# Four down projections of a two-layer decoder step with seven block products per pair of output chunks in place of eight

## The chip, the cores and the metric

One core of one Trainium2 chip. The metric is the device time of one launch in microseconds (us). Engines: PE is TensorE (PEld its weight loads), DVE is VectorE, ACT is ScalarE, POOL is GpSimd, SP is SyncE, which here only issues DMAs.

## What is computed

One inference step of a two-layer trunk for 512 prompt tokens and 8 x 4 sample tokens, 544 columns in all, width 1024, in float32. Each layer mixes (attention with a short convolution in layer 0, a gated MLP in layer 1) and then has the part that matters here:

```python
h = modulate(rms_norm(x, norm_g[layer, 1]), sh2, sc2)
x = x + g2[:, None, :] * (jnp.square(jax.nn.relu(h @ w_ff1[layer])) @ w_ff2[layer])
```

`w_ff1` is 1024 x 4096, `w_ff2` 4096 x 1024. The last step is an RMS norm of `x`.

## The kernel before

**Tiles.** Activations stand transposed: channels on the 128 partitions, the 544 tokens as columns. `x` is 8 chunks of 128 x 544. A *unit* gives one chunk of 128 output channels: 8 contraction chunks k, each in three products (w_hi with the high part of the activation, w_hi with its low part, w_lo with the high part; a float32 value is held as a sum of two fp32r values) and two halves of `T0W` = 272 columns, so 48 matmuls into the two banks of `G[t % 2]`. Units are numbered t = 0 to 191. The page counts the last 16 as parts of another size (L2051).

**Weights.** SP loads panels of 256 output columns (1 MB) into `raw[:, p % 2]` in `load_panel`; panel p waits until `lo_done` says that the units of panel p - 2 are split. For each unit ACT copies 128 x 1024 of the panel to `w_hi` (`split_hi`, L624) and DVE writes the residue, panel less w_hi, to `w_lo` (`split_lo`, L1013), three units ahead (`LA`), in four slots.

**The feed-forward part** (`ff`, on each engine) has four blocks b of 8 units up and 8 units down, over 1024 of the 4096 hidden channels each. Up: ACT takes relu of the banks into `rel`, DVE multiplies it with the banks (the square), and the result goes to `hid`, high and low part (`step_relu`, L644, L646, L1027, L1031). Down: unit s adds hid times w_ff2 to x chunk s, scaled by a gate (`step_resid`, L1043, L1046, L1050). In layer 0 each up unit is preceded on PE by an `ada_chunk` (L1669), 8 matmuls with a 1 MB block of `w_ada` that POOL loads (`load_ada`, L434) once the chunk two before it was used.

**Order.** Each engine's program is written out by hand and runs in order; semaphores join them: `unit_done` (PE), `psum_free` (the bank is read), `hi_done`, `lo_done`, `raw_in`. Blocks 1 and 2 of each layer are one loop on every engine (`Fori(1, 3)`). In this phase POOL does nothing but issue the ada loads.

## Time and profile before

| what | value |
|---|---|
| median of 3 runs | 1365.6 us (1364.85 to 1367.06) |
| profiled execution, span from first to last instruction | 1365.3 us (of this execution no other time is given) |
| instructions | 26614 |
| PE busy | 1336.1 us, 98% |
| DVE busy | 656.9 us, 48% |
| ACT busy | 466.5 us, 34% |
| POOL busy | 195.0 us, 14% |
| mean granted TensorE clock | 0.994 of 2.4 GHz |

Busy shares are of the span. A busy PE is one whose matmuls are in flight; they overlap, so the mean duration of one is longer than the distance to the next.

### The profile page before, as it was taken

The page shows a single profiled execution, that of the slowest core. Times are in us where ns is not written, and L with a number is a line of the kernel's source. Part 1 is how long each engine was busy: PE and PEld are TensorE (multiplying, and loading weights), DVE is VectorE, ACT ScalarE, POOL GpSimd, SP SyncE. Part 2 cuts the span into 40 slices and gives each one's busy share as a digit, 9 for nine tenths or more (in the row PEclk, how much of TensorE's full clock was granted, in tenths as well). Part 3 has the DMA queues.
Part 4 walks back from the last instruction along what each step waited for, and adds up shares of the span by engine and source line. Part 5 has one row for each costly group of instructions (what it writes and reads, how often), then busy time and mean ns, then how long its engine had stood idle before and what let it go on. Part 6 is the DMA issues. An engine that isn't in the chain of part 4 may idle for free.

```text
span 1365.3 us, 26614 instructions
## 1 busy us (share of the span) xinstructions
PE 1336.1 (98%) x10622; PEld 1248.6 (91%) x10622; DVE 656.9 (48%) x1203; ACT 466.5 (34%) x776; POOL 195.0 (14%) x270
## 2 busy tenths in 40 slices
PE   8899999898999999999999999999999999999997
PEld 6789877787888988988999999999999999999997
...
PEclk9999999998999999999999999999999999999999
...
GB/s 338 369 253 246 231 299 235 71 63 173 200 215 155 157 192 207 93 166 187 123 67 88 94 93 62 66 67 94 88 72 130 72 85 91 92 92 93 65 152 97
DMA packets 128813, 195.70 MB, mean 143 GB/s; under 512 B 5884, under 2 KB 104713, under 8 KB 125652
## 3 DMA queue, kind: packets, MB, share of 16 engines
...
q8 instruction: 61, 1.00, 0.3%
...
HBM read 189.82 MB, written 4.62 MB: 142 GB/s over the span
## 4 chain that ended last, share of the span: by engine, by line
PE 92%; DVE 2%; DMA 2%; issue 2%; ACT 1%; POOL 0%; POOLq 0%; DVEq 0%; SPq 0%; ACTq 0%
PE gemm L1634 76%; PE gemm L2051 3%; PE gemm L1789 2%; PE aux_ps L1669 2%; DMA ada_w<-in_w_ada 1%; PE stat_ps L1801 1%; PE aux_ps L1837 1%; PE stat_ps L1738 1%; PE stat_ps L1979 1%; ACT P L833 1%; DMA v_third<-in_cache_v 1%; PE aux_ps L1719 1%; PE gemm L1938 1%; DVE P L1396 0%; PE aux_ps L1777 0%
## 5 line engine op out<-in xcount | busy, mean ns | idle before, releaser
L1634 PE MATMUL gemm<-h_split,w_hi 128*128 128x272 f32 (+1 forms) x3328 | 569.8, 293 | 4.1 <-DVE w_lo L1013 1.8
L1634 PEld LDWEIGHTS gemm<-h_split,w_hi 128*128 128x128 f32 x3328 | 471.0, 189 | 43.2 <-issue 37.9
L1634 PE MATMUL gemm<-h_split,w_lo 128*128 128x272 f32 (+1 forms) x1664 | 346.8, 290 | 0.0
L1634 PE MATMUL gemm<-hid_split,w_hi 128*128 128x272 f32 x2048 | 340.9, 288 | 0.0
L624 ACT ACTIVATE w_hi<-raw_panels 128x1024 fp32r<-128x1024 f32 x192 | 202.1, 1053 | 307.5 <-PE gemm L1634 304.8
L1634 PEld LDWEIGHTS gemm<-hid_split,w_hi 128*128 128x128 f32 x2048 | 289.5, 188 | 0.0
L1013 DVE TENSOR_TENSOR w_lo<-raw_panels,w_hi 128x1024 fp32r<-128x1024 f32 x192 | 234.5, 1223 | 95.6 <-ACT w_hi L624 94.2
L1634 PEld LDWEIGHTS gemm<-h_split,w_lo 128*128 128x128 f32 x1664 | 263.2, 189 | 0.0
L1634 PE MATMUL gemm<-hid_split,w_lo 128*128 128x272 f32 x1024 | 211.6, 288 | 0.0
L1634 PEld LDWEIGHTS gemm<-hid_split,w_lo 128*128 128x128 f32 x1024 | 160.5, 188 | 0.0
L1027 DVE SCALAR_TENSOR_TENSOR ffv<-gemm,rel 128x544 f32<-128x544 f32 x48 | 34.8, 725 | 174.2 <-ACT rel L644 174.2
L1043 DVE TENSOR_TENSOR rtmp<-gemm,adaT 128x32 f32<-128x32 f32 x72 | 13.8, 191 | 191.8 <-PE gemm L1634 191.8
L644 ACT ACTIVATE rel<-gemm 128x544 f32<-128x544 f32 x48 | 30.0, 625 | 204.1 <-PE gemm L1634 204.1
L443 POOL TENSOR_TENSOR ssq<-ssq,sq 128x544 f32<-128x544 f32 x18 | 38.1, 2116 | 225.7 <-ACT sq L663 225.4
L1046 DVE SCALAR_TENSOR_TENSOR x_resid<-gemm,adaT,x_resid 128x512 f32<-128x512 f32 (+1 forms) x72 | 53.8, 747 | 0.0
L2051 PE MATMUL gemm<-hid_split,w_hi 128*128 128x256 f32 (+1 forms) x256 | 50.1, 293 | 0.1
L637 ACT ACTIVATE ab<-gemm 128x544 f32<-128x544 f32 x24 | 15.0, 624 | 80.6 <-PE gemm L1634 80.6
L434 POOL DMA_DIRECT2D ada_w<-in_w_ada x24 | 12.9, 536 | 207.2 <-PE aux_ps L1669 206.2
L1031 DVE TENSOR_TENSOR hid_split<-ffv,hid_split 128x544 f32 (+1 forms) x48 | 34.8, 726 | 11.6 <-ACT hid_split L646 11.1
L2051 PEld LDWEIGHTS gemm<-hid_split,w_hi 128*128 128x128 f32 x256 | 39.9, 188 | 0.4 <-DVE hid_split L1031 0.3
L1255 DVE COPY kT_pages<-gemm 128x512 f32<-128x512 f32 x32 | 22.1, 692 | 36.3 <-PE gemm L1789 35.8
L1789 PE MATMUL gemm<-ident,kv_ring 128*128 128x128 f32 x256 | 37.4, 274 | 0.0
...
## 6 DMA issues: line engine op xcount, KB each, us to landing
raw_panels<-in_w_ff SPq DMA_DIRECT2D x68, 1024.0 KB, 5.5
ada_w<-in_w_ada POOLq DMA_DIRECT2D x36, 1024.0 KB, 5.3
...
raw_panels<-in_w_in_ab SPq DMA_DIRECT2D x12, 1024.0 KB, 10.5
...
raw_panels<-in_w_in_c SPq DMA_DIRECT2D x8, 1024.0 KB, 5.7
...
```

The costliest lines, as they stand in the source:

```text
L443: nc.gpsimd.tensor_tensor(ssq[:, :], ssq[:, :], sq[:, m % 2, :], ALU.add).then_inc(s["acc"], 1)
L624: A(w_hi[:, s, :, :], raw[:, (s // 2) % 2, :, 128 * (s % 2):128 * (s % 2) + 128], ACT.Copy).then_inc(hi_done, 1)
L644: A(rel[:, s % 2, :], gall[s % 2], ACT.Relu).then_inc(relu_r, 1)
L1013: V.tensor_tensor(w_lo[:, s, :, :], raw[:, (s // 2) % 2, :, 128 * (s % 2):128 * (s % 2) + 128], w_hi[:, s, :, :].bitcast(f32), ALU.subtrac ...
L1027: V.scalar_tensor_tensor(ffv[:, :], gall[s % 2], 0.0, rel[:, s % 2, :], ALU.max, ALU.mult).then_inc(psum_free, 1)
L1031: V.tensor_tensor(hid[:, ds(m, 1), 1, :], ffv[:, :].unsqueeze(1), hid[:, ds(m, 1), 0, :].bitcast(f32), ALU.subtract).then_inc(hid_rdy, 1)
L1046: V.scalar_tensor_tensor(xp, gp[s % 2], adaT[:, ds(gate + m, 1), 0:1].rearrange("p a r -> p (a r)"), xp, ALU.mult, ALU.add).then_inc(res_t ...
L1255: V.tensor_copy(kT[:, :, b, 128 * pg:128 * pg + 128], KTB[1].rearrange("p (r n) -> p r n", r=4)).then_inc(kt_dve, 1)
L1634: ins = mm(G[slot][:, 512 - T0W * (1 - half):512 + (T0W + rows) * half], w[:, s, k, :], rhs(k, part, T0W * half, T0W + rows * half), start ...
L1669: ins = mm(AP[32 * j:32 * j + 32, :], cT[:, k, :], ada_w[:, k % 2, 512 * j:512 * j + 512], start=(k == 0), stop=(k == KC - 1))
L1789: ins = tr(KTB[n % 2][:, 128 * pr:128 * pr + 128], kv_ring[:, pos % 8, 128 * pr:128 * pr + 128], ident[:, :])
L2051: ins = mm(last_rows(t % 2, ps), w[:, t % 4, k, :], hid[:, k, part, cols], start=(k == 0 and w is w_hi and part == 0), stop=(k == KC - 1 a ...
```

## The change

Blocks 1 and 2 of both layers, `FAST`, are built anew; blocks 0 and 3 stay. The down projection takes output chunks in four pairs j. The pair's weights are four quarters q(odd, m) of one panel (even or odd contraction chunks, first or second output chunk), and the hidden activations four quarters too (even or odd chunks, left or right 272 columns). In place of eight quarter products there are seven (Winograd's form of Strassen's scheme). A *product* is 12 matmuls: 4 contraction chunks, three high and low terms. In the order of PE's loop, k = 0 to 6 in the code and products 1 to 7 here:

| product | weight form | hidden form | bank |
|---|---|---|---|
| 1 | quarter | hid_b1 (even, left) | SB0 |
| 2 | w_sum 0 | hid_t1 (sum) | SB5 |
| 3 | w_sum 1 | hid_t2 (sum) | SB1, on a copy of product 1 |
| 4 | quarter | hid_b2 left (odd) | SB0, on product 1 |
| 5 | w_sum 2 | hid_t3 (sum) | SB1, on |
| 6 | w_sum 3 | hid_b2 right | SB5, on product 2 |
| 7 | quarter | hid_t4 (sum) | SB1, on |

SB0 and SB5 are the banks of G[0], SB1 alternates between those of G[1]. **POOL** makes the four weight sums (`weight_sums`, 512 wide) and four hidden sums per two hidden chunks (`hid_sums`, 272 wide). **ACT** copies product 1 from SB0 into SB1 (`seed`), product 2 to `p_cp` (`keep_p5`), SB1 after product 3 to `p_cp` (`keep_u2`), and makes the high parts of all seven forms (`form_hi`) and of the hidden forms. **DVE** makes the low parts, the residues (`form_lo`, `hid_rest`), and adds to x: `add_c11` from SB0, `sum_c22` (SB1 and p_cp, before product 7) and `add_c22`, `sum_c12` (SB5 and p_cp, which frees the bank for the next pair) and `add_c12`, `add_c21`, `add_samples`. The sums and forms of pair j + 1 are made during pair j; those of pair 0 during the up phase, its sums after hidden chunk 3. Constants and small tiles are moved to make room for `hid_t4`, semaphores of the attention part are used again, and the loops over blocks 1 and 2 are written out.

```diff
+        FAST = (1, 2)
+        SB0, SB5 = G[0][:, 512 - T0W:512], G[0][:, 512:512 + T0W]
+        SB1 = [G[1][:, 512 - T0W:512], G[1][:, 512:512 + T0W]]
+        HID_FORM = [(hid_b1, 0, 1), (hid_t1, 0, 2), (hid_t2, 0, 4), (hid_b2, 0, 3), (hid_t3, 0, 6), (hid_b2, T0W, 3), (None, 0, 5)]
...
+        W_RAW = {0: (0, 0), 3: (1, 0), 6: (1, 1)}
+        W_SUM = {1: 0, 2: 1, 4: 2, 5: 3}
...
+            def weight_sums(B, j, t):
+
+                G_, p = 4 * B + j, t // 2
+                pool.wait_ge(raw_in[p % 2], 16 * (p // 2 + 1))
+                if G_:
+                    pool.wait_ge(lo_form, LO_FORM0 + 5 * (G_ - 1) + 2)
+                nc.gpsimd.tensor_tensor(w_sum[:, 0, :, :], w_quarter(raw, p, 0, 1), w_quarter(raw, p, 1, 1),
+                                        ALU.add).then_inc(ws_add, 1)
+                pool.wait_ge(ws_add, WS_ADD0 + 4 * G_ + 1)
+                if G_:
+                    pool.wait_ge(lo_form, LO_FORM0 + 5 * (G_ - 1) + 3)
+                nc.gpsimd.tensor_tensor(w_sum[:, 1, :, :], w_sum[:, 0, :, :], w_quarter(raw, p, 0, 0),
+                                        ALU.add).then_inc(ws_add, 1)
+                if G_:
+                    pool.wait_ge(lo_form, LO_FORM0 + 5 * G_)
+                nc.gpsimd.tensor_tensor(w_sum[:, 2, :, :], w_quarter(raw, p, 0, 0), w_quarter(raw, p, 0, 1),
+                                        ALU.add).then_inc(ws_add, 1)
+                pool.wait_ge(ws_add, WS_ADD0 + 4 * G_ + 2)
+                if G_:
+                    pool.wait_ge(lo_done, PAIR_T[G_ - 1] + 1)
+                nc.gpsimd.tensor_tensor(w_sum[:, 3, :, :], w_sum[:, 1, :, :], w_quarter(raw, p, 1, 0),
+                                        ALU.add).then_inc(ws_add, 1)
...
+            def fast_block(layer, b):
+
+                B, T = fast_ix(layer, b), (T_FF1 if layer else T_FF0) + 16 * b
+                for s in range(8):
+                    if layer == 0 and 34 + 8 * (b - 1) + s < 48:
+                        load_second(34 + 8 * (b - 1) + s)
+                    hid_sums(B, s // 2, T + s, s % 2)
+                    if s == 3:
+                        weight_sums(B, 0, T + 8)
+                for j in range(1, 4):
+                    weight_sums(B, j, T + 8 + 2 * j)
...
+                A(w_part(w_hi, k), src, ACT.Copy).then_inc(hi_form if k < 5 else hi_done, 1)
...
+                def seed(j):
+                    n, t = 4 * B + j, PAIR_T[4 * B + j]
+                    act.wait_ge(prod, PROD0 + 5 * n + 1)
+                    act.wait_ge(psum_free, t if j > 1 else PAIR_T[4 * B] + 2)
+                    A(SB1[j % 2], SB0, ACT.Copy).then_inc(bank_cp, 1)
...
+                def keep_p5(j):
+                    n = 4 * B + j
...
+                    A(p_cp[:, 0, :], SB5, ACT.Copy).then_inc(bank_cp, 1)
...
+                def keep_u2(j):
+                    n, t = 4 * B + j, PAIR_T[4 * B + j]
+                    act.wait_ge(prod, PROD0 + 5 * n + 3)
+                    act.wait_ge(psum_free, t + 1)
+                    A(p_cp[:, 1, :], SB1[j % 2], ACT.Copy).then_inc(bank_cp, 1)
...
+                seed(0)
+                hid_t2_hi(4 * B + 3, 3)
+                keep_p5(0)
+                hid_t4_hi(4 * B + 3, 3)
+                form_hi(B, 0, 6)
+                keep_u2(0)
+                hid_t3_hi(4 * B + 3, 3)
+                for k in range(7):
+                    form_hi(B, 1, k)
+                for j in range(1, 3):
+                    seed(j)
+                    form_hi(B, j + 1, 0)
+                    keep_p5(j)
+                    form_hi(B, j + 1, 1)
+                    keep_u2(j)
+                    for k in range(2, 7):
+                        form_hi(B, j + 1, k)
+                u, n = PAIR_T[4 * B] + 8, 4 * B + 3
+                seed(3)
+                keep_p5(3)
+                split_next(u)
+                keep_u2(3)
+                act.wait_ge(prod, PROD0 + 5 * n + 4)
+                split_next(u + 1)
+                split_next(u + 2)
...
 
+            def form_lo(B, j, k):
+
+                n, t = 4 * B + j, PAIR_T[4 * B + j]
+                p = t // 2
+                if k < 5:
+                    dve.wait_ge(hi_form, HI_FORM0 + 5 * n + k + 1)
+                else:
+                    dve.wait_ge(hi_done, t + k - 4)
+                src = w_quarter(raw, p, *W_RAW[k]) if k in W_RAW else w_sum[:, W_SUM[k], :, :]
+                V.tensor_tensor(w_part(w_lo, k), src, w_part(w_hi, k).bitcast(f32),
+                                ALU.subtract).then_inc(lo_form if k < 5 else lo_done, 1)
...
+                def add_c11(j):
+                    n, t, m = place_at(j)
+                    dve.wait_ge(prod, PROD0 + 5 * n + 4)
+                    dve.wait_ge(comb, COMB0 + 6 * n)
+                    dve.wait_ge(psum_free, t + 2)
+                    V.scalar_tensor_tensor(x[:, m, 0:T0W], SB0, gate_pm[:, m, 0:1], x[:, m, 0:T0W],
+                                           ALU.mult, ALU.add).then_inc(comb, 1)
+
+                def sum_c22(j):
+                    n, t, m = place_at(j)
+                    dve.wait_ge(prod, PROD0 + 5 * n + 5)
+                    dve.wait_ge(bank_cp, BANK_CP0 + 3 * n + 2)
+                    V.tensor_tensor(c_sum[:, 1, :], SB1[j % 2], p_cp[:, 0, :], ALU.add).then_inc(comb, 1)
...
+                def sum_c12(j):
+                    n, t, m = place_at(j)
+                    dve.wait_ge(unit_done, UD0 + t + 1)
+                    dve.wait_ge(bank_cp, BANK_CP0 + 3 * n + 3)
+                    V.tensor_tensor(c_sum[:, 0, :], SB5, p_cp[:, 1, :], ALU.add).then_inc(psum_free, 1)
...
+                hid_t2_lo(4 * B + 3, 3)
+                hid_t4_lo(4 * B + 3, 3)
+                form_lo(B, 0, 6)
+                hid_t3_lo(4 * B + 3, 3)
+                add_c11(0)
+                if layer == 0:
+                    ada_turn(3 + b)
+                form_lo(B, 1, 0)
+                form_lo(B, 1, 1)
+                sum_c22(0)
+                form_lo(B, 1, 2)
+                add_c22(0)
+                form_lo(B, 1, 3)
+                sum_c12(0)
+                form_lo(B, 1, 4)
+                add_c12(0)
+                add_c21(0)
+                form_lo(B, 1, 5)
+                add_samples(0)
+                form_lo(B, 1, 6)
+                for j in range(1, 3):
+                    for k in range(3):
+                        form_lo(B, j + 1, k)
+                    add_c11(j)
+                    form_lo(B, j + 1, 3)
+                    sum_c22(j)
+                    form_lo(B, j + 1, 4)
+                    add_c22(j)
+                    sum_c12(j)
+                    form_lo(B, j + 1, 5)
+                    add_c12(j)
+                    add_c21(j)
+                    form_lo(B, j + 1, 6)
+                    add_samples(j)
+                split_next(u)
+                add_c11(3)
+                sum_c22(3)
+                split_next(u + 1)
+                add_c22(3)
+                sum_c12(3)
+                split_next(u + 2)
+                add_c12(3)
+                add_c21(3)
+                add_samples(3)
...
+            def fast_down(B):
+
+                for j in range(4):
+                    n, t = 4 * B + j, PAIR_T[4 * B + j]
+                    for k, bank in enumerate((SB0, SB5, SB1[j % 2], SB0, SB1[j % 2], SB5, SB1[j % 2])):
+                        if k < 5:
+                            pe.wait_ge(lo_form, LO_FORM0 + 5 * n + k + 1)
+                        else:
+                            pe.wait_ge(lo_done, t + k - 4)
+                        if k < 2:
+                            pe.wait_ge(psum_free, t + 1)
+                        if k == 0 and j:
+                            pe.wait_ge(comb, COMB0 + 6 * (n - 1) + 1)
+                        if k == 2:
+                            pe.wait_ge(bank_cp, BANK_CP0 + 3 * n + 1)
+                        if k == 4:
+                            pe.wait_ge(bank_cp, BANK_CP0 + 3 * n + 3)
+                        if k == 6:
+                            pe.wait_ge(comb, COMB0 + 6 * n + 2)
+                        buf, c0, ready = HID_FORM[k]
+                        for i in range(4):
+                            if j == 0:
+                                pe.wait_ge(hid_lo, HID_LO0 + 6 * (4 * B + i) + ready)
+                            for w, part in ((w_hi, 0), (w_hi, 1), (w_lo, 0)):
+                                rows = hid_t4[i][:, part, :] if buf is None else buf[:, i, part, c0:c0 + T0W]
+                                ins = mm(bank, w_part(w, k)[:, i, :], rows, start=(k < 2 and i == 0 and w is w_hi and part == 0),
+                                         stop=(k > 2 and k != 4 and i == 3 and w is w_lo), skip_group_check=True)
+                        ins.then_inc(prod if k < 5 else unit_done, 1)
...
-                with pe.Fori(1, 3) as b:
+                for b in FAST:
                     up_ada(b) if layer == 0 else up(b)
-                    down(b)
+                    fast_down(fast_ix(layer, b))
```

How the change moves the instructions, at two places. First DVE at the start of a down projection, one unit before (two rows of loop control at its head), in layer 0:

```order
L1013 TENSOR_TENSOR w_lo<-raw_panels,w_hi 128x1024
L1041 REGISTER_ALU
L1043 ISA
L1043 TENSOR_TENSOR rtmp<-gemm,adaT 128x32
L1046 ISA
L1046 SCALAR_TENSOR_TENSOR x_resid<-gemm,adaT,x_resid 128x512
L1048 ISA
L1050 ISA
L1050 TENSOR_TENSOR x_resid<-x_resid,rtmp 128x32
```

and now, from the last hidden sums of the up phase on (hid_t_136, _146 and _137 are t2, t4 and t3; L1659 is `form_lo`, L1718 `add_c11`, L1725 `sum_c22`, L1730 `add_c22`):

```order
L1666 SCALAR_TENSOR_TENSOR hid_t_136<-t_sum,hid_t_136 128x272
L1669 TENSOR_TENSOR hid_t_146<-t_sum_142,hid_t_146 128x272
L1659 TENSOR_TENSOR w_lo<-raw_panels,w_hi 128x512
L1669 TENSOR_TENSOR hid_t_137<-t_sum,hid_t_137 128x272
L1718 SCALAR_TENSOR_TENSOR x_resid<-gemm,gate_pm,x_resid 128x272
L1271 TENSOR_TENSOR adaT<-aux_ps,vec 128x4x9 x4
L1659 TENSOR_TENSOR w_lo<-raw_panels,w_hi 128x512
L1659 TENSOR_TENSOR w_lo<-w_sum,w_hi 128x512
L1725 TENSOR_TENSOR c_sum<-gemm,p_cp 128x272
L1659 TENSOR_TENSOR w_lo<-w_sum,w_hi 128x512
L1730 SCALAR_TENSOR_TENSOR x_resid<-c_sum,gate_pm,x_resid 128x240
L1659 TENSOR_TENSOR w_lo<-raw_panels,w_hi 128x512
```

Between the first hidden residue and the addition before product 7 there now stand the residue of form 7, t3, an addition, the ada copies and two residues of the next pair. Second, POOL in the up phase of layer 0, before, its loop:

```order
L592 UNCONDITIONAL_BRANCH
L592 ISA
L434 ISA
L434 DMA ada_w<-in_w_ada 128x2048
L434 ISA
L434 DMA ada_w<-in_w_ada 128x2048
L592 REGISTER_ALU
L592 COMPARE_AND_BRANCH
```

and now, from unit 2 to unit 4 (L671 to L680 are the hidden sums, L646 to L660 the weight sums of pair 0):

```order
L479 DMA ada_w<-in_w_ada 128x2048
L676 TENSOR_TENSOR t_sum<-h_act,t_sum 128x272
L678 TENSOR_TENSOR t_sum_140<-t_sum,h_act 128x272
L680 TENSOR_TENSOR t_sum<-h_act 128x272
L646 TENSOR_TENSOR w_sum<-raw_panels 128x512
L651 TENSOR_TENSOR w_sum<-w_sum,raw_panels 128x512
L655 TENSOR_TENSOR w_sum<-raw_panels 128x512
L660 TENSOR_TENSOR w_sum<-w_sum,raw_panels 128x512
L479 DMA ada_w<-in_w_ada 128x2048
L671 TENSOR_TENSOR t_sum<-h_act 128x272
```

The ada load that belongs to unit 4 stands behind the hidden sums and the four weight sums.

## Rows read from the trace of the kernel before

**Rows 1.** the page, busy shares; PEclk the granted clock by slices
```profile
PE 1336.1 (98%) x10622; PEld 1248.6 (91%) x10622; DVE 656.9 (48%) x1203; ACT 466.5 (34%) x776; POOL 195.0 (14%) x270
...
PEclk9999999998999999999999999999999999999999
```

**Rows 2.** chain of waits, down projection and up phase (start us, us, what)
```profile
549.81 42.19 PE gemm L1634 x336
...
500.11 1.00 PE aux_ps L1669 x8
501.10 6.25 PE gemm L1634 x48
```

**Rows 3.** busy time by window, one down projection (count in brackets)
```profile
core 0: us, PE busy (x) PEld busy (x) DVE busy (x) ACT busy (x) POOL busy (x), PEclk, DMA share, GB/s
...
543.78:591.90 48.12, 48.12 (x386) 48.12 (x385) 18.40 (x35) 9.52 (x10) 0.00 (x0) 1.00 0.29 88
```

**Rows 4.** groups by form on ACT: busy us, mean ns | idle before
```profile
L624 ACT ACTIVATE w_hi<-raw_panels 128x1024 fp32r<-128x1024 f32 x192 | 202.1, 1053 | 307.5 <-PE gemm L1634 304.8 <-PE gemm L2051 2.8
L674 ACT ACTIVATE h_split<-uu 128x544 fp32r<-128x544 f32 x24 | 15.9, 661 | 2.0 <-DVE uu L1104 1.8
L902 ACT ACTIVATE y_tok<-aux_ps 128x256 f32<-128x256 f32 x8 | 3.0, 373 | 3.5 <-PE aux_ps L2035 3.5
L827 ACT ACTIVATE v_tok<-stat_ps 128x512 f32<-128x512 f32 x2 | 1.1, 596 | 0.1
L909 ACT ACTIVATE fin_junk<-aux_ps 128x128 f32<-128x128 f32 x16 | 4.1, 265 | 0.0
```

**Rows 5.** the same on DVE
```profile
L1013 DVE TENSOR_TENSOR w_lo<-raw_panels,w_hi 128x1024 fp32r<-128x1024 f32 x192 | 234.5, 1223 | 95.6 <-ACT w_hi L624 94.2 <-issue 0.7
L1082 DVE TENSOR_TENSOR h_split<-hf,h_split 128x544 fp32r<-128x544 f32 x24 | 17.4, 724 | 14.4 <-ACT h_split L725 14.4
L1445 DVE SCALAR_TENSOR_TENSOR x_resid<-gemm,adaT,x_resid 128x256 f32<-128x256 f32 x8 | 3.9, 483 | 4.7 <-PE gemm L2051 4.7
```

**Rows 6.** the same on POOL
```profile
L546 POOL TENSOR_TENSOR u_pad<-ab 128x512 f32<-128x512 f32 x4 | 5.1, 1287 | 0.0
L548 POOL TENSOR_TENSOR u_smp<-ab 128x32 f32<-128x32 f32 x4 | 1.0, 254 | 0.0
L558 POOL TENSOR_TENSOR ab<-acc_cv,t_cv 128x544 f32<-128x544 f32 x4 | 5.5, 1386 | 0.3
```

**Rows 7.** timelines of DVE and POOL where they meet (start us, us)
```profile
307.01 1.22 DVE L1013 TENSOR_TENSOR w_lo<-raw_panels,w_hi 128x1024 fp32r<-128x1024 f32 x1
...
307.11 2.31 POOL L570 TENSOR_TENSOR ab<-ab 128x544 f32<-128x544 f32 x1 [10.78 <-ACT ab L637]
...
342.08 1.21 DVE L1013 TENSOR_TENSOR w_lo<-raw_panels,w_hi 128x1024 fp32r<-128x1024 f32 x1
343.22 1.88 DVE L1110 TENSOR_TENSOR h_split<-uu,h_split 128x544 fp32r<-128x544 f32 x1
...
342.25 2.27 POOL L443 TENSOR_TENSOR ssq<-ssq,sq 128x544 f32<-128x544 f32 x1
```

**Rows 8.** timelines of both, the DVE operation reading PSUM
```profile
247.44 1.57 POOL L552 TENSOR_SCALAR t_cv<-u_pad,vec 128x512 f32<-128x512 f32 x1
...
247.51 0.42 DVE L1383 CUSTOM_DVE_ANT_0 P<-gemm,dist_h 128x256 f32<-128x256 f32 x1 [1.37 <-PE gemm L1938]
```

**Rows 9.** DMA issues: count, KB each, median us from issue to landing
```profile
raw_panels<-in_w_ff SPq DMA_DIRECT2D x68, 1024.0 KB, 5.5
ada_w<-in_w_ada POOLq DMA_DIRECT2D x36, 1024.0 KB, 5.3
```

**Rows 10.** windows before the second projection of layer 0, and the longest PE wait there
```profile
305.00:314.70 9.70, 6.26 (x48) 4.43 (x46) 4.97 (x11) 8.03 (x16) 3.08 (x2) 1.00 0.41 125
314.70:321.60 6.90, 5.95 (x26) 5.98 (x27) 6.62 (x11) 3.07 (x6) 1.06 (x2) 0.51 0.36 135
...
PE gemm L1634 <- DVE mix_lo L1429: 3.1, 1, 3.1
```

268 lines of the change are left out of this document (217 added, 51 removed).

## The prediction, made before the change was run

> **What bounds the kernel now.** I read the busy shares first: the reader is to see TensorE (PE) busy for 98% of the span, at the full granted clock of 2.4 GHz in all slices but the first [rows 1]. So only fewer PE instructions, or more PE idle time, can move the time. Next the chain of waits over one down projection: it is one unbroken piece of 336 matmuls in 42.19 us, 0.1256 us each, with no other engine in it [rows 2]. A unit of 48 is 6.03 us, eight units 48.2 us. Then the windows: in such a projection VectorE (DVE) is busy 18.4 of 48.1 us, ScalarE (ACT) 9.5, GpSimd (POOL) 0 [rows 3]. By shares there is room on all three for more work.
>
> **The change part by part.**
>
> *Removed products.* Each fast pair of output chunks takes seven products of 12 matmuls with 272 columns, 84, where two units took 96. The columns of each are as before. Four pairs in four blocks: 16 x 12 = 192 fewer matmuls, 192 x 0.1256 = **-24.1 us**. A block of four pairs would take 42.2 us, a pair 10.55. What is left out is all on the path.
>
> *Added on ACT.* Per pair seven 512-wide copies instead of two of 1024. The trace has 1.053 us for 1024 and 0.661 for 544 [rows 4]; on that line 512 is 0.64. Three bank copies of 272 columns are new. No row shows a copy from PSUM to PSUM; between 0.265 us (128 columns) and 0.60 (512), the nearest is 0.373 for 256 columns, so 0.40 [rows 4]. In all 7 x 0.64 + 3 x 0.40 = 5.7 of 10.55 us. The first copy (seed) can start at 1.7 us of a pair, when product 1 is through, and PE wants it at 3.0; the third is wanted 1.5 us after it can start. Both ends of the copy's price fit, so I cost them at nothing; what covers them is the product between, 1.51 us.
>
> *Added on DVE.* Seven residues of 512 (0.69 each, between 0.724 for 544 and 1.223 for 1024 [rows 5]: 0.727 less 32 x 1.04 ns), four operations on banks and two on sums at 0.42 to 0.50 (0.483 for 256 columns), two small ones of 0.2: 8.1 us per pair, about 7 where one starts 0.08 before the other ends. Beside a PE of 10.55 us this fits alone.
>
> *Added on POOL.* Four 512-wide sums per pair. The trace has the same form at 1.287 us and 32 columns at 0.254, so 272 is 0.77 [rows 6]. Per pair 5.2 us, and the last chunk's three hidden sums are 2.3.
>
> *The two together.* This decides. In [rows 7] a POOL operation started at 307.11, 0.10 after a residue, and took 2.31 us, while such a one takes 1.39 on its own [rows 6]: it stood until about 308.04, so the residue held it up for some 1.05 of its 1.22 us. At 343.22 a DVE residue took 1.88 us instead of 0.73, behind a POOL sum that ended at 344.52, and that sum (2.27 instead of some 1.4) had itself stood behind the w_lo of 342.08. So two SBUF inputs on DVE and a POOL operation exclude each other, and the one that stands waiting goes next, ahead of what follows on the other's queue. Against that, a DVE operation with one input in PSUM took its 0.42 us beside a running POOL operation [rows 8]. Of a pair's DVE work 7 x 0.69, two additions of 0.46 and the small ones have two SBUF inputs, 6.2 us, and POOL adds 5.2: 11.4 us of a thing that one at a time may use, in 10.55 us of PE. I take a 512 residue to hold it 0.55 us, a 272 one 0.30, a 512 sum 1.15, a 272 sum 0.63 (durations less 0.14, the lead with which the waiting one began at 344.38).
>
> *The first pair of a block*, from the end of the last up unit. ACT's relu and DVE's square are through at 1.6. POOL's three hidden sums alternate with DVE's residues: through at 2.4, 3.65, 4.6. Weight sum 0 for pair 1 holds 4.75 to 5.9, the residue of form 7 comes 5.9 to 6.4, weight sum 1 6.4 to 7.6, and only then the residue of t3, at 8.0. PE wants it at 7.2, for the last quarter of product 5: wait 0.8. Sum 2 holds 7.9 to 9.0, a form's residue to 9.6, sum 3 to 10.7, the next residue to 11.2, and behind it in DVE's order stands the addition of bank copy and SB1, done at 11.6; PE could have begun product 7 at 9.9: wait 1.7. Residue, addition, the next panel's sum 0 (12.4 to 13.55), residue, and the addition that frees SB5 is done at 14.45; PE ended the pair at 13.15: wait 1.3. Together 3.8 to 3.9 us, four times: **+15.5**.
>
> *Pairs 1 to 3.* A panel's slot is now free only when form 7's residue is done, some 5 us into a pair; it lands 5.5 us later [rows 9]. So POOL's sums fall behind DVE's two urgent additions, and DVE, which waits for ACT and for products in the first 5 us of a pair, catches up there. I find the additions 0.2 to 0.5 us ahead of PE in pairs 1 and 2: nothing, but thin. Pair 3 has no sums: nothing.
>
> *The ada loads.* In layer 0 POOL now issues load 34+s after hidden sums, and that of s = 4 after the four weight sums of s = 3. From the start of unit 4: 1.5 for relu and square, 2.9 for three sums and a residue between, then 4 x 1.29 and some 0.5 of waiting is 10.1; landing takes 5.3 [rows 9], 15.4. PE wants it after two units of 7.25 us (6.25 and 1.00 [rows 2]), at 14.5: 0.9 us late, in two blocks: **+2**. If POOL waits nowhere it is 0.4, if behind every residue 2 each.
>
> *Waits on PE.* Products have up to four semaphores each. The piece of 48 after an ada chunk took 6.25 instead of 6.03 [rows 2]: at most 0.22 per pair, at least 0; I take a quarter, 16 x 0.06: **+1**. Unrolled loops and moved tiles: nothing, by the unbroken piece of [rows 2].
>
> *The clock.* The new waits of 0.8, 1.7 and 1.3 us come in one pair. In the trace PE was busy 6.26 of 9.70 us up to 314.70, waits of up to 3.1 us among them, and the granted clock then stood at 0.51, the level of 1.2 GHz, for 6.9 us, in which 26 matmuls took 5.95 us [rows 10]. The first pair would be busy 10.55 of 14.4 us, with no single wait as long, and I cost the clock at nothing. The Trainium skill ("TensorE: Matmul & The Clock Gate", "A second HAM failure mode: psum-queue depth-cycling") has a kernel that cycled through PSUM banks, idled briefly between groups of matmuls, and whose clock went up and down for it; this kernel's groups do so now too, and by that rule the time would be rival 4's, 1373.
>
> Sum: 1365.3 - 24.1 + 15.5 + 2 + 1 = 1359.7, against the profiled execution's span; the median of the runs is 0.3 above it. Forecast **1360**.
>
> **The rivals.**
>
> 1. *The additions cover everything* (POOL and DVE get along). For it: shares of 18 and 0 in 48 us. Against: [rows 7]. Time: 1365.3 - 24.1 + 3 = 1344.
>
> 2. *DVE keeps the turn* where it has the next instruction ready. For it: of two ready at the same time the in-order engine is quicker by a semaphore. Against: the DVE row at 343.22 came right behind w_lo and still lost to POOL. In the first pair t3's residue would be in time and only the addition that frees SB5 late, behind form 3 and its sum, about 1.7 us. 1365.3 - 24.1 + 6.8 + 3 = 1351.
>
> 3. *Slower: the middle pairs do not keep pace.* Mechanism: sums land before DVE's additions in pairs 1 and 2 too, so DVE runs without a gap, 7 us of its own and 5.2 behind POOL, 12.1 us per pair where PE needs 10.55. Place: the addition of SB1 and p_cp before product 7, and the one that frees SB5. For it: my slack there is 0.2 to 0.5 us, and a panel that lands in 4.5 uses it up. Against: DVE's idle first 5 us. Price 1.5 us for each of eight pairs: +12, 1371.7. It decides from 0.7 us per pair, where the gain of 5.6 is gone.
>
> 4. *The clock falls in each block* after the first pair's waits. For it: [rows 10]. Against: shorter waits, and a whole up phase without one in front. 26 matmuls at 5.95 instead of 26 x 0.1256 = 3.27 us: 2.7 and up to 3.4 us a fall, four times: 1373.
>
> **How the numbers follow.** Forecast 0.46 (1354 to 1366), rival 1 0.13, rival 2 0.18, rival 3 0.18, rival 4 0.05. About 0.2% (2.7 us) is what a measurement of this kernel can tell from no change: faster is below 1362.9, slower above 1368.3. Of the forecast's 0.46 some 0.33 lie below 1362.9 and 0.13 within; rivals 1 and 2 are faster; of rival 3 some 0.13 are slower and 0.05 within; rival 4 is slower. Faster 0.64, same 0.18, slower 0.18. The range leaves out the far side of rival 1 and the worst of rival 3: 1345 to 1371. The forecast alone has 1354 to 1366.
>
> **What would show it.** Right: 192 fewer matmuls in the projections; the first pair of each of the four blocks at 14 to 15 us and the others near 10.6; PE's idle time in the first pair ended by the DVE addition into c_sum, with POOL's w_sum rows and DVE's w_lo rows lengthened where they meet (w_sum means well over 1.3 us, w_lo 512 over 0.7); one PE wait of about 1 us for the ada load before unit 6. Wrong: w_sum and w_lo rows at their own durations (rival 1); idle before all pairs alike (rival 3); a granted clock of 0.5 inside a projection (rival 4). Matmuls of 272 columns further apart than 0.126 us without a wait would make the first term wrong.

## The result and the profile after

| | before | changed |
|---|---|---|
| median of 5 runs, us | 1364.93 (1364.81 to 1367.06) | 1376.03 (1370.6 to 1378.41) |
| ratio, 95% interval | | 1.0075 (1.0055 to 1.0094) |
| profiled execution, time | not given | 1370.6 |
| profiled execution, span | 1365.3 | 1368.5 |
| mean granted clock, profiled execution | 0.994 | 0.993 |

The change makes the kernel 0.75% slower. 1360 was predicted, within 1345 to 1371. The changed kernel's five executions also lie 8 us apart where the five of the one before lie 2 apart (in a larger sample that one spreads too: 23 executions beside the last experiments lay between 1363.8 and 1371.6), and its profiled execution is its fastest. The other four have mean granted clocks of 0.989 to 0.992.

The removed products are there: 10430 matmuls instead of 10622 [rows 1]. TensorE's busy time fell by 19.5 us and its share from 98 to 96%, so the gain went into idle time. From the page's busy shares:

```profile
PE 1316.6 (96%) x10430; PEld 1224.6 (89%) x10430; DVE 790.1 (58%) x1383; ACT 533.4 (39%) x968; POOL 355.0 (26%) x398
```

PE's waits by who ended them (us in total, times, longest us; L2447 is the line of the new products, L1659 `form_lo`, L2036 the ada chunk; the rows of the attention part are left out). The view counts idle time from the end of the last matmul; over its usual distance of 0.1256 us the next matmul comes 0.16 us later than that, and where the text gives one wait of the new products it is this, 0.16 longer:

```profile
PE gemm L2447 <- DVE w_lo L1659: 8.3, 4, 2.4
PE gemm L2447 <- issue: 8.2, 6, 1.7
PE aux_ps L2036 <- DMA ada_w<-in_w_ada: 3.5, 3, 1.3
...
PE gemm L2447 <- DVE hid_t L1669: 2.5, 4, 0.8
```

Four times each: DVE's residue of t3 holds up product 5 (2.5 us in all), and a residue of a weight form, with what follows it, holds up the start of pair 1 (8.3). The wait before product 7, 1.8 us each time, carries the name "issue"; in the timeline below the addition `sum_c22` into c_sum is done at 1120.70 and TensorE loads weights again at 1120.77. Between pairs 1, 2 and 3 there is little, as forecast.

The operations by form, on DVE and then on POOL (busy us, mean ns | idle before):

```profile
L1659 DVE TENSOR_TENSOR w_lo<-w_sum,w_hi 128x512 fp32r<-128x512 f32 x64 | 53.8, 850 | 4.7 <-ACT w_hi L771 4.1
L1659 DVE TENSOR_TENSOR w_lo<-raw_panels,w_hi 128x512 fp32r<-128x512 f32 x48 | 51.2, 1073 | 0.6
```
```profile
L660 POOL TENSOR_TENSOR w_sum<-w_sum,raw_panels 128x512 f32<-128x512 f32 x16 | 25.7, 1607 | 6.3 <-DVE w_lo L1659 6.3
L646 POOL TENSOR_TENSOR w_sum<-raw_panels 128x512 f32<-128x512 f32 x16 | 23.0, 1438 | 22.7 <-DMA raw_panels<-in_w_ff 22.7
L680 POOL TENSOR_TENSOR t_sum<-h_act 128x272 f32<-128x272 f32 x16 | 22.9, 1428 | 0.0
```

Both are lengthened where they meet: the residue stands at 850 and 1073 ns instead of the forecast's 690 (724 to 734 in the two runs without POOL's sums below), the sums of 512 at 1438 to 1607 instead of 1287, the last hidden sum of 272 at 1428 instead of the 770 worked out from [rows 6]. The timeline of DVE and POOL in the first pair of a block of layer 1 (start us, us; in brackets idle time before and what ended it; all rows of DVE and POOL from 1113.44 to 1124.34 but the addition L1718, and two of PEld, which show when TensorE goes on) gives the order:

```profile
1113.44 1.52 POOL L646 TENSOR_TENSOR w_sum<-raw_panels 128x512 f32<-128x512 f32 x1
...
1113.70 1.81 DVE L1659 TENSOR_TENSOR w_lo<-raw_panels,w_hi 128x512 fp32r<-128x512 f32 x1
...
1115.04 1.61 POOL L651 TENSOR_TENSOR w_sum<-w_sum,raw_panels 128x512 f32<-128x512 f32 x1
...
1115.44 1.51 DVE L1669 TENSOR_TENSOR hid_t<-t_sum,hid_t 128x272 fp32r<-128x272 f32 x1
...
1116.61 1.51 POOL L655 TENSOR_TENSOR w_sum<-raw_panels 128x512 f32<-128x512 f32 x1
...
1117.00 0.30 PEld L2447 LDWEIGHTS gemm<-hid_t,w_hi 128*128 128x128 f32 x2 [1.06 <-DVE hid_t L1669]
...
1117.28 1.39 DVE L1659 TENSOR_TENSOR w_lo<-raw_panels,w_hi 128x512 fp32r<-128x512 f32 x1
...
1118.07 1.73 POOL L660 TENSOR_TENSOR w_sum<-w_sum,raw_panels 128x512 f32<-128x512 f32 x1
...
1118.59 1.76 DVE L1659 TENSOR_TENSOR w_lo<-w_sum,w_hi 128x512 fp32r<-128x512 f32 x1
...
1120.27 0.43 DVE L1725 TENSOR_TENSOR c_sum<-gemm,p_cp 128x272 f32<-128x272 f32 x1
...
1120.62 0.68 DVE L1659 TENSOR_TENSOR w_lo<-w_sum,w_hi 128x512 fp32r<-128x512 f32 x1
...
1120.77 0.30 PEld L2447 LDWEIGHTS gemm<-hid_t,w_hi 128*128 128x128 f32 x2 [1.85 <-issue]
1120.91 1.56 POOL L646 TENSOR_TENSOR w_sum<-raw_panels 128x512 f32<-128x512 f32 x1 [1.11 <-DMA raw_panels<-in_w_ff]
...
1121.22 1.51 DVE L1730 SCALAR_TENSOR_TENSOR x_resid<-c_sum,gate_pm,x_resid 128x240 f32<-128x240 f32 x1
...
1122.55 1.31 POOL L651 TENSOR_TENSOR w_sum<-w_sum,raw_panels 128x512 f32<-128x512 f32 x1
1122.66 1.75 DVE L1659 TENSOR_TENSOR w_lo<-raw_panels,w_hi 128x512 fp32r<-128x512 f32 x1
1124.34 0.43 DVE L1737 TENSOR_TENSOR c_sum<-gemm,p_cp 128x272 f32<-128x272 f32 x1
```

Read the rows as one turn each. A POOL sum that starts at 1113.44 pushes the residue beside it to end at 1115.51; that one pushes the sum of 1115.04; that sum pushes t3 to 1116.95, and TensorE loads the weights at 1117.00. The additions into c_sum, with one input in PSUM, take 0.43 us whatever POOL does; they are late only because of what stands before them. The next panel lands at 1120.9, 12.0 us into the block and 0.4 sooner than I had reckoned, and its sums put themselves before L1730 and before one more residue: this makes the third wait the longest, 2.5 us, until the addition at 1124.34.

The clock is the second thing. The same block, up to where the granted clock falls, the fall, and what follows (us, busy us and count of PE, PEld, DVE, ACT, POOL, then PEclk):

```profile
1108.90:1125.30 16.40, 11.57 (x89) 10.98 (x88) 14.64 (x16) 8.19 (x16) 11.98 (x9) 1.00 0.19 64
1125.30:1128.70 3.40, 3.40 (x17) 3.40 (x16) 3.40 (x8) 0.92 (x2) 2.02 (x2) 0.50 0.02 5
1128.70:1140.00 11.30, 10.56 (x84) 10.37 (x84) 9.83 (x13) 4.72 (x10) 6.28 (x5) 1.00 0.28 93
```

TensorE had been busy 11.57 of 16.40 us; 0.4 us after the third wait the granted clock went to 0.50, the level of 1.2 GHz, for 3.4 us. It did so in both blocks of layer 1 of this execution and in neither of layer 0. The four blocks took 46.5, 47.2, 50.0 and 50.2 us (from the first matmul of a block to the last), 193.9 together, where the 48.1 of [rows 3] make 192.5. So of the gain nothing is left even in the fastest execution. The waits for ada are 3.5 us, of which 2.7 lie in the two changed up phases (1.34 at 529.3 and at 635.5) and the rest, at 361.7, outside them; the kernel before had 0.5 us of such waits.

The pair behind a fall (pair 1) takes 13.0 to 13.1 us in place of 10.6. The slowed matmuls are some 1.5 of the 2.4 to 2.5 more. The rest, 0.9 to 1.0, is a wait before pair 2, shown by the timeline of DVE and POOL there:

```profile
1134.12 1.32 POOL L646 TENSOR_TENSOR w_sum<-raw_panels 128x512 f32<-128x512 f32 x1 [4.25 <-DMA raw_panels<-in_w_ff]
1134.16 0.44 DVE L1725 TENSOR_TENSOR c_sum<-gemm,p_cp 128x272 f32<-128x272 f32 x1
1134.82 1.17 DVE L1659 TENSOR_TENSOR w_lo<-w_sum,w_hi 128x512 fp32r<-128x512 f32 x1 [0.22 <-ACT w_hi L771]
1135.52 1.63 POOL L651 TENSOR_TENSOR w_sum<-w_sum,raw_panels 128x512 f32<-128x512 f32 x1
1135.91 1.50 DVE L1730 SCALAR_TENSOR_TENSOR x_resid<-c_sum,gate_pm,x_resid 128x240 f32<-128x240 f32 x1
...
1137.33 0.43 DVE L1737 TENSOR_TENSOR c_sum<-gemm,p_cp 128x272 f32<-128x272 f32 x1
```

The panel lands as soon as in a block without a fall (25.2 us into the block in both), the products end later, and the sums now stand before the additions: the thin 0.2 to 0.5 us by which I had let them pass is used up, in one pair.

### The profile page after: what moved, and what is told of

Same layout as the page of the kernel before. It is cut to its first block, busy times and chain, and to the rows that moved or that the text cites. A ratio compares the mean times of both kernels' runs of the same rounds, so it can differ in the third digit from the quotient of the medians.

```text
span 1368.5 us, 26251 instructions
## 1 busy us (share of the span) xinstructions
PE 1316.6 (96%) x10430; PEld 1224.6 (89%) x10430; DVE 790.1 (58%) x1383; ACT 533.4 (39%) x968; POOL 355.0 (26%) x398
## 4 chain that ended last, share of the span: by engine, by line
PE 49%; DVE 3%; issue 1%; ACT 0%; DMA 0%; POOL 0%; DVEq 0%; POOLq 0%; ACTq 0%
PE gemm L2001 36%; PE gemm L2447 7%; PE gemm L2418 3%; DVE w_lo L1659 1%; DMA ada_w<-in_w_ada 0%; DVE x_resid L1730 0%; PE aux_ps L2530 0%; DVE hid_t L1669 0%; PE stat_ps L2530 0%; PE aux_ps L2521 0%; POOL t_sum L678 0%; PE aux_ps L2036 0%; PE stat_ps L2402 0%; PE aux_ps L2402 0%; PE stat_ps L2067 0%
## 5 line engine op out<-in xcount | busy, mean ns | idle before, releaser
L2001 PE MATMUL gemm<-hid_split,w_hi 128*128 128x272 f32 x1024 | 170.6, 288 | 0.0
L2001 PEld LDWEIGHTS gemm<-hid_split,w_hi 128*128 128x128 f32 x1024 | 144.7, 188 | 0.0
L2447 PE MATMUL gemm<-hid_t,w_hi 128*128 128x272 f32 x512 | 100.1, 292 | 9.2 <-issue 6.6
L2001 PE MATMUL gemm<-hid_split,w_lo 128*128 128x272 f32 x512 | 105.8, 288 | 0.0
L2447 PEld LDWEIGHTS gemm<-hid_t,w_hi 128*128 128x128 f32 x512 | 81.6, 192 | 11.1 <-issue 7.6
L2447 PE MATMUL gemm<-hid_b,w_hi 128*128 128x272 f32 x384 | 75.6, 292 | 9.9 <-DVE w_lo L1659 8.3
L2001 PEld LDWEIGHTS gemm<-hid_split,w_lo 128*128 128x128 f32 x512 | 80.3, 188 | 0.0
L2447 PE MATMUL gemm<-hid_t,w_lo 128*128 128x272 f32 x256 | 74.4, 291 | 0.0
L2447 PEld LDWEIGHTS gemm<-hid_b,w_hi 128*128 128x128 f32 x384 | 61.0, 191 | 11.1 <-DVE w_lo L1659 9.1
L1659 DVE TENSOR_TENSOR w_lo<-w_sum,w_hi 128x512 fp32r<-128x512 f32 x64 | 53.8, 850 | 4.7 <-ACT w_hi L771 4.1
L2447 PE MATMUL gemm<-hid_b,w_lo 128*128 128x272 f32 x192 | 55.9, 291 | 0.0
L1659 DVE TENSOR_TENSOR w_lo<-raw_panels,w_hi 128x512 fp32r<-128x512 f32 x48 | 51.2, 1073 | 0.6
```

The lines of the kernel that those rows point to most:

```text
L1659: V.tensor_tensor(w_part(w_lo, k), src, w_part(w_hi, k).bitcast(f32), ALU.subtract).then_inc(lo_form if k < 5 else lo_done, 1)
L2001: ins = mm(G[slot][:, 512 - T0W * (1 - half):512 + (T0W + rows) * half], w[:, s, k, :], rhs(k, part, T0W * half, T0W + rows * half), start ...
L2447: ins = mm(bank, w_part(w, k)[:, i, :], rows, start=(k < 2 and i == 0 and w is w_hi and part == 0), stop=(k > 2 and k != 4 and i == 3 and ...
```

## The experiments

After the result there were two theories. Mine: the exclusive turn makes first-pair waits, larger than reckoned; those waits pull the clock down, and both add up. The rival: something else in the change costs (semaphores, unrolled loops, copies), and the clock falls for another reason. All experiments start from the changed kernel; "blocks" are the four fast down projections, and a "fall" is a stretch in which the granted clock stood at 0.5. The kernel before, run beside each group of them, had medians of 1365.4 to 1365.6 us.

**The changed kernel again**, no edit.

> The changed kernel once more, for a second profile beside the next kernels on one chip. Both theories: block totals from the first matmul of the seven-product loop to the last near 46.5, 47.2, 50.0, 50.2 us, median 1370 to 1378 us. If the granted clock is what scatters the runs, the slower ones have a lower mean clock and more stretches at 0.5.

1374.67 us (1369.52 to 1376.92), ratio 1.0075 (1.0055 to 1.0096). Now the falls were at 558.7 and 668.0, in both blocks of layer 0, which took 49.8 each; those of layer 1 took 46.8 and 47.6. So a block with a fall takes 2.6 to 3.3 us more than the same block without one. In the two pairs where it is 3.2 or 3.3, the twin's third wait was 1.5 us and not 2.5; with equal waits a fall costs 2.2 to 2.6 us. It does not belong to a place: I had expected the block times of the first profile, place by place.

**No weight sums.** POOL raises its semaphore but adds nothing, and each sum form is split from a raw quarter in its stead (the four down projections compute something else). One of the four sums:

```diff
-                nc.gpsimd.tensor_tensor(w_sum[:, 0, :, :], w_quarter(raw, p, 0, 1), w_quarter(raw, p, 1, 1),
-                                        ALU.add).then_inc(ws_add, 1)
+                pool.sem_inc(ws_add, 1)
```

> The four weight sums of each pair are left out: POOL only raises their semaphore, and ACT and DVE make those forms from raw quarters of the panel (so four weight forms are not the sums). Theory of the turn-taking of POOL sums and DVE residues: the waits of the first pair before products 5 and 7 and before the second pair go, a block takes 42.5 to 43.5 us, the two 0.5 clock stretches go, the ada wait shrinks to nothing; 1345 to 1352 us. Rival, that the bank copies, the ACT forms and the order of DVE's own work set the waits: block totals stay at 46 to 50, over 1362 us.

**The sums as memsets.** POOL writes the same tiles but reads nothing (again another result). One of the four:

```diff
+                nc.gpsimd.memset(w_sum[:, 0, :, :], 0.0).then_inc(ws_add, 1)
```

> The four weight sums are memsets of the same 512 columns (so four weight forms are zeros): POOL works but reads nothing. If two SBUF inputs on DVE exclude only a POOL operation that reads SBUF: residues keep their 0.69 us, first pair near 11 us, about 1348 us. If any POOL operation excludes them, residues stay lengthened by the memset's length and the first pair is 12 to 15 us, 1355 to 1370. If the lateness of the sums themselves sets the waits, it goes by the memset's duration.

1340.96 us, ratio 0.9824 (0.9807 to 0.9842), and 1342.12 us, 0.9827 (0.9809 to 0.9846). Before less the removed products is 1364.9 - 24.1 = 1340.8. I had expected 1345 to 1352 and about 1348: both came out lower. The blocks take 42.3, 42.3, 41.9 and 41.9 us, which is 336 x 0.1256 to 0.3 us, and no fall lies in them. So copies, semaphores, unrolled loops and hidden sums cost nothing that could be seen here, and the whole loss hangs on POOL's weight sums. By form, the residues without POOL's sums, then a residue and a memset of the second kernel:

```profile
L1655 DVE TENSOR_TENSOR w_lo<-raw_panels,w_hi 128x512 fp32r<-128x512 f32 x112 | 80.3, 729 | 20.4 <-ACT w_hi L767 18.4
```
```profile
L1655 DVE TENSOR_TENSOR w_lo<-w_sum,w_hi 128x512 fp32r<-128x512 f32 x64 | 46.0, 724 | 15.6 <-ACT w_hi L767 14.7
...
L650 POOL MEMSET w_sum<- 128x512 f32 x16 | 8.4, 527 | 0.9
```

A GpSimd operation that only writes leaves the residue at 724 to 734 ns. The Trainium skill ("SBUF — State Buffer", "SBUF: two separate sides") says just this: a VectorE operation with two SBUF inputs and a GpSimd operation shut each other out only where the GpSimd one reads SBUF. The trace agrees. A memset is also shorter (527 against 1287 ns), so the pair of runs does not part reading from length by the time alone; the unlengthened residues beside it do.

**Sums of pair 1 earlier**, after hidden sum 6 of the up phase, which takes them out of the first pair.

```diff
+                    if s == 6:
+                        weight_sums(B, 1, T + 10)
-                for j in range(1, 4):
+                for j in range(2, 4):
```

> Nothing left out. POOL makes the sums of the second pair after hidden sum 6, in the up phase, instead of after the last hidden sums. Theory: what stands in DVE's way in the first pair is then only the three hidden sums; waits before products 5 and 7 go (0.7 and 1.8 us), the wait before the second pair shrinks from 1.5 to 2.5 to under 1; blocks 43 to 44.5; no clock stretch at 0.5 in the blocks; 1350 to 1357 us. Rival, that DVE is short of time in the first pair by its own work: waits stay over 2.5 us a block, over 1362 us.

1357.26 us, 0.9949 (0.9936 to 0.9963). PE's waits:

```profile
PE gemm L2449 <- DVE hid_t L1668: 4.0, 4, 1.7
PE gemm L2449 <- DVE c_sum L1727: 3.3, 4, 0.9
```

The three waits of the first pair are gone. The last hidden sums now stand behind the weight sums (0.4 to 0.5 us before product 3 in layer 0, 1.9 in layer 1), some 1.0 stands before product 7 of pair 1, and in one block 1.5 before pair 2. The blocks take 44.1 to 45.5 and no fall lies in them; time and blocks are a little above the 1350 to 1357 and 43 to 44.5 us that I had expected. This move of one call turns the sign of the whole change.

**The ada load before the weight sums.**

```diff
-                    if layer == 0 and 34 + 8 * (b - 1) + s < 48:
+                    if layer == 0 and 34 + 8 * (b - 1) + s < 48 and s != 4:
...
+                    if layer == 0 and s == 3:
+                        load_second(38 + 8 * (b - 1))
```

> Only the ada load of unit 4 in the two fast up phases of layer 0 is issued before the weight sums of the first pair instead of after them. Theory: the waits of PE for ada blocks (3.5 to 4.3 us in the two profiles) go, but for at most 1 us; the blocks' waits stay; median 3 to 4 us under the changed kernel's 1375, so 1371 to 1372. Rival, that these waits come from the landing times beside the panels' loads: they stay, 1375 us.

1371.32 us, 1.0041 (1.0027 to 1.0055), against the changed kernel's 1376.03 and 1374.67: 3 to 5 us. The two ada waits in the changed up phases (1.3 us each, 1.2 and 1.4 in the repeat) are gone; the 0.9 us left in this profile lie before them. Two falls lay in its blocks, at 558.3 and 1220.5, one in each layer.

**DVE's order in the first pair**: t3 before the residue of form 7 (on ACT too), `sum_c22` and `sum_c12` one residue earlier.

```diff
-                form_lo(B, 0, 6)
                 hid_t3_lo(4 * B + 3, 3)
+                form_lo(B, 0, 6)
...
                 form_lo(B, 1, 0)
-                form_lo(B, 1, 1)
                 sum_c22(0)
-                form_lo(B, 1, 2)
+                form_lo(B, 1, 1)
```

> Only the order in the first pair: on ACT the high part of t3 before the copy of SB1 and form 7; on DVE the residue of t3 before form 7's, the addition before product 7 after one residue of the next pair instead of two, and the one that frees SB5 a residue earlier. Theory (in-order DVE behind POOL's turns): the wait in product 5 goes to 0 to 0.3, before product 7 from 1.8 to 0 to 0.4, before the second pair 0 to 2.5; blocks 43.5 to 46, 1355 to 1366 us. Rival, that DVE's total of turns in the first pair is what lacks, in whatever order: the waits move to before the second and third pair and the blocks stay within 1 us of 46.5 to 50.

1362.65 us, 0.9977 (0.9968 to 0.9986). Product 5 waits no longer, the other two first-pair waits are 0.9 to 1.3 and 1.1, and 1.6 came anew before product 7 of pair 1. So a part of the waits only moved, as the rival of this run had it, and the waits of a block shrank from 3.8 to 5.3 us to 3.6 to 4.0. The blocks take 46.1 to 46.5, 185.1 together, where the changed kernel's four without a fall (46.5, 47.2, 46.8, 47.6) make 188.1. That is 3 us of the 12 to 13 by which the medians differ, and 1 to 2 more are shorter ada waits (2.4 in all). No fall lay in its blocks; what the other 7 to 9 us are this profile does not show, and falls in the blocks of the changed kernel are what fits. (It is the slowest of its ten executions, 1366.0, with three falls before the blocks.)

**TensorE kept busy in layer 1**: 14 matmuls into an unused bank before pair 1.

```diff
+                    if j == 1 and B >= 2:
+                        for _ in range(14):
+                            mm(ST[:, 1, 0:T0W], hid_b1[:, 0, 0, 0:128], hid_b1[:, 0, 0, :], start=True, stop=True)
```

> Nothing left out; 14 more matmuls of 272 columns (1.76 us, into a bank that nothing reads) in each of the two fast projections of layer 1, where PE waits 1.5 to 2.5 us before the second pair. If the granted clock falls because of PE's idle time in the first pair: no stretch at 0.5 in these two projections in this profile and no added time there (block 46.5 to 48.5). If it falls for another reason, it still falls in some, 50 us. What falls in layer 0 is not touched, so in the median only some 0 to 4 us less than 1375.

1374.27 us, 1.0067 (1.0053 to 1.0082). The falls were in layer 0, none in layer 1. The unchanged repeat had the same pattern, so this run told nothing apart; the next two were made for that.

**Waits without contention.** The kernel without sums, and TensorE waits before product 7 and before pair 1, each time for four memsets of POOL.

```diff
+                pool.wait_ge(unit_done, UD0 + T + 9)
+                for i in range(4):
+                    ins = nc.gpsimd.memset(w_sum[:, i, :, :], 0.0)
+                ins.then_inc(ws_add, 1)
...
+                        if (j, k) in ((0, 6), (1, 0)):
+                            pe.wait_ge(ws_add, WS_ADD0 + 18 * B + 9 + j)
```

> The kernel of no_sums (GpSimd raises its semaphore without making the weight sums, every form is split from a raw quarter, so nothing contends), with two pure waits put in front of TensorE in each of the four fast blocks: before product 7 of the first pair and before the second pair, each until GpSimd has made four 128x512 memsets (2.1 us by the 527 ns of memset_sums, some 2.3 with the semaphores). no_sums stood at 1341.0. If waits alone make the granted clock fall, as I read it: 1341 + 4 x 4.6 = 1359.4 without a fall, and two to four falls of 2.7 us on top, 1364 to 1370, with stretches at 0.5 inside or just behind the first pairs. If the clock falls for the work that contends (or for something else in the changed kernel) and not for TensorE's waits: 1358 to 1361 and no stretch at 0.5 in any of the four blocks.

**Contention with the waits filled.** The changed kernel, with 12 and 14 matmuls for nothing in its second and third wait, in all four blocks. The first (0.6 to 1.0 us), 0.3 of the second and 0.8 of the third stay.

```diff
+                        if (j, k) in ((0, 6), (1, 0)):
+                            for _ in range(12 if k else 14):
+                                mm(ST[:, 1, 0:T0W], hid_b1[:, 0, 0, 0:128], hid_b1[:, 0, 0, :], start=True, stop=True)
```

> The changed kernel, in which TensorE makes matmuls for nothing (272 columns, into a bank that nobody reads) where it would wait: 12 before product 7 of the first pair and 14 before the second pair, now in all four fast blocks, 1.5 and 1.8 us of the 1.8 and 1.5 to 2.5 us of those waits. Waits of DVE and GpSimd stay. If TensorE's idle time is what makes the granted clock fall: no stretch at 0.5 in the four blocks, each of them 46.3 to 47.5 us, and 1370 to 1372 in median where the changed kernel has 1376.0. If the fall has another cause: two falls or more as before, 1375 to 1377. If a filler reaches beyond a wait, up to 0.3 us per block more than I say.

1369.52 us (1364.96 to 1375.33), ratio 1.0022 (1.0005 to 1.0039), and 1366.94 us (1365.0 to 1370.37), ratio 1.0005 (0.9994 to 1.0017). The four blocks of each, first with bare waits, then filled, in windows (us, busy us and count as above; PEclk is the third number from the end):

```profile
542.70:591.60 48.90, 44.42 (x338) 43.85 (x336) 30.39 (x62) 22.45 (x42) 6.69 (x11) 0.93 0.27 87
649.90:696.80 46.90, 42.48 (x339) 42.10 (x338) 30.36 (x62) 22.47 (x42) 6.70 (x11) 1.00 0.28 91
1108.20:1156.50 48.30, 43.98 (x338) 43.59 (x337) 30.00 (x58) 22.82 (x42) 6.71 (x11) 0.96 0.27 88
1205.00:1253.70 48.70, 44.38 (x338) 43.90 (x337) 30.01 (x58) 22.76 (x42) 6.70 (x11) 0.93 0.27 87
```
```profile
543.30:591.10 47.80, 46.26 (x365) 45.45 (x363) 41.05 (x62) 22.63 (x42) 21.23 (x15) 1.00 0.27 89
650.80:698.00 47.20, 45.99 (x365) 45.39 (x364) 40.54 (x62) 22.64 (x42) 21.44 (x15) 1.00 0.28 90
1109.50:1157.60 48.10, 46.17 (x364) 45.38 (x363) 41.25 (x58) 23.06 (x42) 21.30 (x15) 1.00 0.27 88
1206.00:1253.60 47.60, 45.96 (x364) 45.35 (x363) 40.81 (x58) 22.99 (x42) 21.38 (x15) 1.00 0.28 89
```

With waits alone the clock fell in three of four blocks, and only the block at full clock takes the 46.9 us of its work and waits, 42.2 + 2.2 + 2.5. In the median this kernel stands 9.7 us above 1341 + 4 x 4.7. The falls began at 554.8, 1124.8 and 1217.0. In the second case both waits were over (the last at 1123.4). In the other two only the first was, 0.8 us before, and the second fell into the slow stretch, which then lasted 6.8 us in place of 3.4. With all the contention and POOL's 21 us per block, but TensorE busy, it fell in none, and the kernel is 8 to 9 us faster than the changed one (1374.7 and 1376.0) though TensorE does 104 matmuls more. The mean granted clock of its twelve executions is 0.994 to 0.997, that of the changed kernel's nine 0.989 to 0.994, that of the twelve with bare waits 0.985 to 0.994, though POOL adds no weights there. The clock falls for TensorE's waits. I had written 1370 to 1372 for the filled kernel, since the profiles had led me to allow for two falls in a usual execution, and 46.3 to 47.5 us for its blocks, which took up to 48.1.

**Everything moved**: the ada load first; of pair 1's sums two after hidden sum 6 and two after the last hidden sums; t3 first; `sum_c22` and `sum_c12` before the residues that stood ahead of them, in all pairs.

```diff
+                    if s == 6:
+                        first_sums(B, 1, T + 10)
+                last_sums(B, 1, T + 10)
...
                     add_c11(j)
-                    form_lo(B, j + 1, 3)
                     sum_c22(j)
-                    form_lo(B, j + 1, 4)
-                    add_c22(j)
+                    form_lo(B, j + 1, 3)
                     sum_c12(j)
+                    form_lo(B, j + 1, 4)
+                    add_c22(j)
```

> Nothing left out. All together: the ada load first; POOL's first two sums for the second pair after hidden sum 6, the other two after the last hidden sums; t3 before form 7; in all pairs the two bank additions on DVE directly behind what they wait for. Theory: first pair 10.6 to 11.3, second and third 10.5 to 11, blocks 42.2 to 44, ada wait under 1 us, no clock stretch at 0.5: 1342 to 1350 us, against 1341 without any weight sums. Rival, that turns lack altogether: blocks over 45, 1355 or more.

1354.25 us (1350.26 to 1357.79), ratio 0.9921 (0.9904 to 0.9937). It beats both kernels, but not by what I had expected: 1342 to 1350, with blocks of 42.2 to 44 us. The blocks take 44.7 us each, with the clock at full level. What is left is 0.6 us before product 7 of pair 0, and behind it 1.7 before product 7 of pair 1 in layer 0, or in layer 1 some 0.6 for ACT's copy before product 5 of pair 1 and 0.6 before product 7 of pair 2. The profile is of the fastest execution (clock 0.999); the other five have 0.994 to 0.997, and where their clock fell is not known.

```profile
PE gemm L2460 <- DVE c_sum L1738: 4.1, 5, 1.5
PE gemm L2460 <- issue: 1.6, 4, 0.4
```

## Why the prediction was wrong

The step that failed is the clock, costed at nothing; beside it the waits of the first pair, +15.5, were too small by 4. Step by step, against the sum 1365.3 - 24.1 + 15.5 + 2 + 1:

- **Removed products, -24.1**: right. Without sums the kernel stands at 1340.96, within 0.2 of 1364.9 less 24.1.
- **Added on ACT, nothing**: right. The bank copies of 272 columns took 0.38 to 0.40 us, and no wait for them shows.
- **DVE and POOL exclude each other, the waiting one goes next**: right, with the durations of both lengthened where they meet and PSUM readers untouched. The rivals 1 and 2 (1344, 1351) fall with it.
- **The first pair, +15.5**: right in its places, too small in size. Product 5: 0.8 forecast, 0.6 in layer 0 and 1.0 in layer 1. Product 7: 1.7 forecast, 1.8 measured. Before pair 1: 1.3 forecast, 1.5 or 2.5 measured, and that is the part that was too small. I had let the next panel's first sum begin at 12.4 us of the pair, with one sum and one residue before the addition that frees SB5; it began at 1120.91, 12.0 us after the block's start at 1108.9, and two sums, the addition L1730 and a residue came before. The four blocks without a fall make 188.1 us against 168.5 without sums: +19.6, 4.1 more than forecast. Of these 4.1, 2.8 are the third wait (1.5 in two of the four, 2.5 in two; it is 2.5 in six of the eight blocks of the two profiles) and 0.4 the second; the rest is spread over small steps.
- **Pairs 1 to 3, nothing, but thin**: right without a fall (at most 0.2 us there, and 0.4 to 0.5 before pair 2 in two blocks with fillers). After a fall the cover is gone and 0.9 to 1.0 us stands before pair 2. Rival 3's mechanism exists, then, in one pair and set off by the clock.
- **The ada loads, +2**: 2.7 and 2.6 in the changed up phases of the two profiles, 3.5 and 4.3 with a wait before them, against 0.5 in the kernel before. The load that was waited for at 529.3 was issued at 523.95 and took the forecast 5.3 us to land; it was issued 0.4 later than reckoned, since the hidden and weight sums before it took 9.1 us and not 8.6.
- **Waits on PE, +1**: nothing measurable; without sums a block takes 336 x 0.1256 to 0.3 us.
- **The clock, nothing**: this failed. It is the largest miss, 5.8 us in each profiled execution, and without it the sum below stays just under the kernel before. I took the longest single wait as what matters and found 1.7 us short beside the 3.1 of [rows 10]. Bare waits of 2.2 and 2.5 us behind 9 us of unbroken work suffice, and in two of three falls the first of them did. Rival 4, at a chance of 0.05, is what happened, in two of the four blocks of each profiled execution.

The trace of the kernel before could have told me. In [rows 10] the wait of 3.1 us ended at 315.65, so the fall at 314.7 came after 2.2 us of it (and 5 us after one of 1.2). And there is another fall, at 38.25, which the prediction does not use. TensorE's only wait in the 8 us before it was this one:

```profile
PE gemm L1634 <- DVE w_lo L1013: 1.8, 1, 1.8
```
```profile
32.00:38.20 6.20, 4.42 (x39) 4.18 (x38) 5.31 (x8) 3.64 (x5) 2.88 (x6) 1.00 1.03 390
38.20:41.70 3.50, 3.50 (x18) 3.50 (x18) 2.58 (x5) 2.04 (x4) 1.04 (x3) 0.51 1.03 389
```

The forecast's waits before product 7 and before pair 1 were 1.7 and 1.3 us.

With measured terms: 1340.8 + 19.6 (blocks without a fall) + 3.9 (ada, mean of two profiles) = 1364.3, and 1370.1 with the two falls of 2.9 us that each profile shows (longer third waits beside them included), where those two executions took 1370.6 and 1369.5. The median of 1376.0 asks for four, one per block. The mean clocks point the same way: some 0.5% less than in the filled kernel is 6.9 us of clock, and a stretch of 3.4 us at half speed is 1.7. But they are coarse: the execution of 1376.03 us had 0.992, only 1.4 us of clock below the profiled one, and falls outside the blocks come and go too (two in the first profile, one in the repeat). So four is an estimate, not shown; no profile has more than two in the blocks.

The rule cited in the prediction (the Trainium skill, "TensorE: Matmul & The Clock Gate", "A second HAM failure mode: psum-queue depth-cycling"), that short idle times between groups of matmuls can make the clock go up and down, bore out in its effect: 3.4 us at 0.50, two times in the blocks of each profile of the changed kernel, and the 8 to 9 us that fillers gave back. That it is the idle time and not the banks is what the runs add: the kernel without sums goes through the same banks, and its clock did not fall in any block. Rival 4's price of 2.7 us a fall was near the 2.2 to 2.6 measured, its 3.4 too high. That its 1373 lies close to the measured time is in part luck, since the median has the larger waits in it as well. Its chance was wrong.

One more reading of [rows 1] was wrong, without effect: the slice with a lower clock is the tenth, not the first.

Open: why one block falls and its twin does not. Of the eight blocks in the two profiles of the changed kernel, two had a third wait of only 1.5 us, and neither fell; six had one of 2.5 us, and four fell. The kernel with the ada load moved has the same pattern: one of 1.5 us, no fall, and three of 2.5, two falls. The kernel with DVE reordered had waits of 0.9 to 1.3, 1.1 and 1.6 us in two pairs and no fall in its blocks. No run here sets a limit between them.
